# Hybrid attention layer on eight cores: a ring of four row slots, own mean squares picked by one-hot matmuls, queries in forward order copied from the key tiles

### What is the reference?

```python
h    = rms_norm(x, norm_gain)
proj = h @ w_in     # qa 512, ka 128, va 128, ga 512, qb 512, kb 512, vb 512, gb 512, fb 8
qa, ka, qb, kb = rms_norm of each head's 64 columns
ya = window_attention(qa, ka, va, sinks, rel_bias_table)   # chunks of 64: chunk c reads chunks c-1 and c
log_f = log_sigmoid(fb + b_forget)
yb = forgetting_attention(qb, kb, vb, log_f)               # causal, bias c_t - c_s, c = cumsum(log_f)
y  = concat(ya * silu(ga), yb * silu(gb))
out = x + y @ w_out
```

### What does the change do?

It does five things.

1. The ring of x's rows gets four slots; the two new ones lie where the split own rows go later.
2. Tiles 8 to 10 of the rows and the third transposed tile are no longer loaded, gained or squared. The mean squares of the rows of LOW, HIGH and OWN are picked from those of tiles 0 to 7: three matmuls with one-hot matrices, a mask and a sum over eight on DVE. The one-hot matrices and masks are a new input `picks` (128 x 408 float32, 209 KB).
3. Queries stay in forward order. Their split tiles are copied, by ACT (high) and DVE (low), out of the second halves of LOW's and HIGH's split tiles.
4. Since a DRAM window can't step backwards, `toep_row` is written 64 times to DRAM (8 x 64 x 192 values, 393 KB), and the windows step by 191 values; the host no longer reverses rows.
5. Orders: on SP, SM's halves go ahead of rows 4 to 7, and QB's load goes behind the bias round trip, which waits for the ACT copy too; on ACT, rows 6 and 7 and the copy go ahead of SM's splits; on DVE, the bias row goes ahead of QA's first split, `scale_v` goes in two groups of four behind QB's and behind A's gates, and the mean squares of the own rows go behind K0's sum; on PE, the bias product goes ahead of SM.

```diff
-        xt = place("xt", [P, 2, DM], F32, r_n)
+        xt = [place(f"xt{i}", [P, DM], F32, o) for i, o in enumerate((r_n, r_n + 4096, r_rev, r_rev + 4096))]
...
 def load_rows(i):
-                if i >= 2:
-                    sp.wait_ge(s_xsq, i - 1)
+                if i >= 4:
+                    sp.wait_ge(s_xsq, i - 3)
...
+            sp.dma_start(picks[:, :], picks_in).then_inc(s_pk, 16)
             for i in range(4):
                 load_rows(i)
-            load_w("SM", [0])
-            load_rows(4)
-            load_w("SM", [1])
-            load_rows(5)
-            load_own(REV)
-            for i in range(6, NX):
+            load_w("SM")
+            for i in range(4, NT):
                 load_rows(i)
             load_w("QA")
-            load_w("QB")
 
             sp.wait_ge(s_tbe, 1)
-            sp.dma_start(toep_dram, toep_row[:, :]).then_inc(s_toepw, 16)
+            sp.dma_start(toep_dram, toep_row[:, :].unsqueeze(1).to_broadcast([NH, CHUNK, TOEP])).then_inc(s_toepw, 16)
             sp.wait_ge(s_toepw, 16)
+            sp.wait_ge(s_own, 1)
             sp.wait_ge(s_proj, proj_no("SM"))
             for r in range(2):
                 for u in range(2):
-                    window = bass.AP(tensor=toep_dram.tensor, offset=r * TOEP, ap=[[1, CHUNK], [2 * TOEP, NP], [1, P]])
+                    window = bass.AP(tensor=toep_dram.tensor, offset=r * CHUNK * TOEP + CHUNK - 1,
+                                     ap=[[TOEP - 1, CHUNK], [2 * CHUNK * TOEP, NP], [1, P]])
                     sp.dma_start(prob_a[half_rows(r), :, u, :], window).then_inc(s_spread, 16)
+            load_w("QB")
             load_w("GA")
...
 # POOL
-            for j in range(3):
+            for j in range(2):
                 pool.wait_ge(s_xq[j], 16)
...
             pool.wait_ge(s_proj, proj_no("SM"))
+            pool.wait_ge(s_ownlo, 1)
             nc.gpsimd.memset(qa_diag[:, :, :, :], 0.0).then_inc(s_qaz, 1)
...
 # ACT
+            def gather_own_hi():
+                act.wait_ge(s_xhi, 2 * NK + 2)
+                act.wait_ge(s_xsq, NT)
+                nc.scalar.copy(own_hi[:, :, :].rearrange("p k (j c) -> p j k c", j=2),
+                               f32(kv_hi[:, :, :, CHUNK:P])).then_inc(s_own, 1)
...
             store_v(6)
+            for i in range(6, NT):
+                square_rows(i)
+            gather_own_hi()
             split_hi("SM", range(3))
             store_v(7)
             split_hi("SM", [3])
-            split_own_hi(REV)
-            for i in range(6, NT):
-                square_rows(i)
             x_root(0, slice(0, NT))
-            for j in (LOW, HIGH, REV):
-                square_rows(NT + j)
...
 # DVE
+            def gather_own_lo():
+                dve.wait_ge(s_xsq, NT)
+                dve.wait_ge(s_xlo, 2 * NK + 2)
+                nc.vector.tensor_copy(own_lo[:, :, :].rearrange("p k (j c) -> p j k c", j=2),
+                                      f32(kv_lo[:, :, :, CHUNK:P])).then_inc(s_ownlo, 1)
...
+                    dve.wait_ge(s_pick, 1)
+                    dve.wait_ge(s_pk, 16)
+                    nc.vector.tensor_tensor(picked[:, :, :], ps[:, 7, 256:256 + 3 * NT].rearrange("p (j t) -> p j t", j=3),
+                                            picks[:, 3 * P:N_PICK].rearrange("p (j t) -> p j t", j=3),
+                                            ALU.mult).then_inc(s_picked, 1)
+                    dve.wait_ge(s_picked, 1)
+                    nc.vector.tensor_reduce(x_ms[:, tiles], picked[:, :, :], AX.X, ALU.add).then_inc(s_xms, 1)
...
             split_lo("SM", [3])
-            split_own_lo(REV)
+            gather_own_lo()
             mean_squares(0, slice(0, NT))
...
+            sum_squares("K0")
             mean_squares(1, slice(NT, NX))
-            sum_squares("K0")
             scaled("K0")
             x_rstd(1, slice(NT, NX))
+            dve.wait_ge(s_tb, 1)
+            nc.vector.tensor_scalar(toep_row[:, :], ps[0:NH, 7, 0:TOEP], -1.0, None, ALU.mult).then_inc(s_tbe, 1)
             split_lo("QA", range(2))
             sum_squares("KA")
             scaled("KA")
-            for t in range(NT):
-                scale_v(t)
-
-            dve.wait_ge(s_tb, 1)
-            nc.vector.tensor_scalar(toep_row[:, :], ps[0:NH, 7, 0:TOEP], -1.0, None, ALU.mult).then_inc(s_tbe, 1)
             split_lo("QA", range(2, 4))
...
             scaled("QB")
+            for t in range(4):
+                scale_v(t)
             split_lo("GA", range(2, 4))
...
             nc.vector.tensor_tensor(g, g, rd_a.unsqueeze(2).to_broadcast([P, NH, HD]), ALU.mult).then_inc(s_ga, 1)
+            for t in range(4, NT):
+                scale_v(t)
             sum_squares("K5")
...
 # PE
             keys(0)
 
+            pe.wait_ge(s_vd, 8)
+            pe.wait_ge(s_tab, 32)
+            nc.tensor.matmul(ps[0:NH, 7, 0:TOEP], table, hot[:, :], start=True, stop=True).then_inc(s_tb, 1)
             pe.wait_ge(s_va, 7)
             pe.wait_ge(s_xlo, 2 * NK + 2)
             project(None, "SM", ps[:, 2, 0:2 * KV], kv_hi[:, 0], kv_lo[:, 0], True, False)
             project("SM", "SM", ps[:, 2, 2 * KV:4 * KV], kv_hi[:, 1], kv_lo[:, 1], False, True)
 
-            pe.wait_ge(s_tab, 32)
-            pe.wait_ge(s_vd, 8)
-            nc.tensor.matmul(ps[0:NH, 7, 0:TOEP], table, hot[:, :], start=True, stop=True).then_inc(s_tb, 1)
+            pe.wait_ge(s_pk, 16)
+            pe.wait_ge(s_xms, 1)
+            for j in (LOW, HIGH, OWN):
+                mm = nc.tensor.matmul(ps[:, 7, 256 + j * NT:256 + (j + 1) * NT], picks[:, j * P:(j + 1) * P],
+                                      x_ms[:, 0:NT], start=True, stop=True)
+            mm.then_inc(s_pick, 1)
             keys(1)
```

More of the change, by code:

```diff
@@ L61 @@
 BANK = {"SM": 2, "QA": 3, "QB": 5, "GA": 2, "GB": 6}
-LOW, HIGH, REV = 0, 1, 2
+LOW, HIGH, OWN = 0, 1, 2
+N_PICK = 3 * (P + NT)
 NX = NT + 3
@@ L159, in hybrid_layer @@
                                   for i, n in enumerate(("fbuf", "fneg", "flog", "fsum")))
+        picks = place("picks", [P, N_PICK], F32, o_q + 5120)
+        picked = place("picked", [P, 3, NT], F32, o_q + 6784)
         small = place("small", [P, 192], F32)
@@ L500, in split_own_hi @@
                     act.wait_ge(s_mask, 2)
-                hi, raw = (rev_hi[:, :, :], rev_raw[:, :, :]) if j == REV else (kv_hi[:, j, :, :], kv_raw[:, j, :, :])
-                nc.scalar.copy(hi, raw).then_inc(s_xhi, 1)
+                nc.scalar.copy(kv_hi[:, j, :, :], kv_raw[:, j, :, :]).then_inc(s_xhi, 1)
+            def gather_own_hi():
[3 more added lines that the diff above has]
+                               f32(kv_hi[:, :, :, CHUNK:P])).then_inc(s_own, 1)
             def store_v(t):
@@ L541, in root @@
                 else:
-                    x = int(name[1]) if name[0] == "K" else NT + REV
+                    x = int(name[1]) if name[0] == "K" else NT + OWN
                     last = nc.scalar.activation(rt[:, 0:NH], ss[:, 0:NH], ACT.Sqrt, bias=x_eps[:, x:x + 1])
@@ L1322, in build @@
 def build(nc, arrays):
-    names = ["x_first", "x_late", "w_f", "xqT", "x_tok", "w_main", "w_sm", "w_out", "small", "table", "one_hot"]
+    names = ["x_first", "x_late", "w_f", "x_pairs", "x_tok", "x_own", "w_main", "w_sm", "w_out", "small", "table", "one_hot",
+             "picks"]
     args = [nc.dram_tensor(n + "_in", list(arrays[n + "_in"].shape), F32, kind="ExternalInput").ap() for n in names]
-    toep_dram = nc.dram_tensor("toep_rows", (NH, TOEP), F32).ap()
+    toep_dram = nc.dram_tensor("toep_rows", (NH, CHUNK, TOEP), F32).ap()
     c_dram = nc.dram_tensor("c_rows_dram", (NH * NT, P), F32).ap()
@@ L1368 @@
         low, high = c, 2 * CORES - 1 - c
-        tiles = [np.concatenate([chunks[max(low - 1, 0)], chunks[low]]),
-                 np.concatenate([chunks[high - 1], chunks[high]]),
-                 np.concatenate([chunks[low][::-1], chunks[high][::-1]])]
-        back = np.tile(CHUNK - 1 - np.arange(CHUNK), 2)
-        place = np.stack([low * CHUNK + back, high * CHUNK + back, np.full(P, 0.0 if c else BIG)],
-                         axis=1).astype(np.float32)
+        previous, queries = (max(low - 1, 0), high - 1), (low, high)
+        tiles = [(previous[0], low), (previous[1], high), (low, high)]
+        tokens = np.stack([np.concatenate([np.arange(CHUNK) + CHUNK * n for n in t]) for t in tiles])
+        picks = (np.arange(P)[:, None, None] == tokens[None] % P).reshape(P, 3 * P)
+        tile_of = (tokens.T[:, :, None] // P == np.arange(NT)).reshape(P, 3 * NT)
+        place = np.stack([low * CHUNK + np.arange(P) % CHUNK, high * CHUNK + np.arange(P) % CHUNK,
+                          np.full(P, 0.0 if c else BIG)], axis=1).astype(np.float32)
         in_maps.append({
             **shared,
-            "xqT_in": np.stack([slices(t.T).reshape(P, DM) for t in tiles]),
-            "x_tok_in": np.concatenate([x] + tiles, axis=0),
```

(4 more changed lines are left out.)

66 lines of the change are left out of this document (35 added, 31 removed).

### What does the profiler show before the change?

One profiled execution on the slowest core, in us unless ns is written; L12 is line 12 of the kernel. 1 busy time (PEld: TensorE's weight loads), 2 busy tenths in 40 slices (PEclk: granted clock), 3 DMA queues, 4 the chain that ended last, 5 costly groups with the idle time before them and its releaser, 6 DMA issues.

```text
span 201.9 us, 2990 instructions; the slowest of 8 cores (193.5 to 201.9 us)
## 1 busy us (share of the span) xinstructions
PE 177.9 (88%) x1110; PEld 157.6 (78%) x1110; DVE 114.3 (57%) x232; ACT 113.9 (56%) x199; POOL 54.9 (27%) x37
## 2 busy tenths in 40 slices
PE   7699999999999920749999699897999999999992
PEld 7599999999988710527888488686888879899991
DVE  0568678961067002899960695899634487452322
ACT  4477568642276449725520979972099989851110
POOL 5900005500040100000005022296319912843000
PEclk9999999999999996586999999999999999999999
DMA  6999999169963693064399179999303760020002
GB/s 144 248 344 323 318 357 318 47 200 276 261 203 103 226 294 107 6 201 91 143 105 330 72 165 337 248 281 253 71 0 104 213 205 0 6 101 0 0 3 104
DMA packets 12157, 34.37 MB, mean 170 GB/s; under 512 B 1416, under 2 KB 3824, under 8 KB 10608
## 3 DMA queue, kind: packets, MB, share of 16 engines
q1 hardware_dynamic: 11856, 34.15, 57.2%
q10 hardware_dynamic: 288, 0.05, 0.2%
HBM read 33.63 MB, written 0.56 MB: 169 GB/s over the span
## 4 chain that ended last, share of the span: by engine, by line
DMA 33%; PE 29%; ACT 13%; DVE 12%; issue 4%; POOL 4%; SPq 2%; DVEq 0%; ACTq 0%
DMA kv_raw<-xqT_in 9%; DMA xt<-x_tok_in 7%; PE ps L1041 6%; PE ps L1043 6%; PE ps L1042 6%; PE ps L1262 5%; DMA w_raw<-w_main_in 5%; DMA rev_raw<-xqT_in 5%; DVE w_lo L759 5%; DMA first<-x_first_in 4%; PE ps L1037 4%; ACT xt L521 3%; DMA toep_rows<-toep_row 3%; POOL kv_raw L447 3%; ACT w_hi L517 2%
## 5 line engine op out<-in xcount | busy, mean ns | idle before, releaser
L759 DVE TENSOR_TENSOR w_lo<-w_raw,w_hi 128x1024 fp32r<-128x1024 f32 (+1 forms) x24 | 33.1, 1424 | 20.2 <-ACT w_hi L517 20.2
L1093 PE MATMUL ps<-vf_hi,hT_hi 128*128 128x256 f32 (+1 forms) x128 | 35.2, 284 | 2.1 <-DVE vf_lo L816 1.4
L1093 PE MATMUL ps<-vf_hi,hT_lo 128*128 128x256 f32 (+1 forms) x128 | 35.1, 283 | 0.0
L517 ACT CAST w_hi<-w_raw 128x1024 fp32r<-128x1024 f32 (+1 forms) x32 | 30.3, 988 | 8.4 <-DMA w_raw<-w_main_in 8.4
L1093 PE MATMUL ps<-vf_lo,hT_hi 128*128 128x256 f32 (+1 forms) x128 | 35.0, 282 | 0.0
L1093 PEld LDWEIGHTS ps<-vf_hi,hT_hi 128*128 128x128 f32 x128 | 23.6, 188 | 2.6 <-DVE vf_lo L816 1.6
L1041 PE MATMUL ps<-w_hi,hT_hi 128*128 128x512 f32 x64 | 25.3, 396 | 0.0
L1043 PE MATMUL ps<-w_hi,hT_lo 128*128 128x512 f32 x64 | 24.9, 390 | 0.0
L1042 PE MATMUL ps<-w_lo,hT_hi 128*128 128x512 f32 x64 | 24.9, 390 | 0.0
L1093 PEld LDWEIGHTS ps<-vf_hi,hT_lo 128*128 128x128 f32 x128 | 23.6, 188 | 0.0
L1093 PEld LDWEIGHTS ps<-vf_lo,hT_hi 128*128 128x128 f32 x128 | 23.6, 188 | 0.0
(11 more groups left out here) (154 smaller groups left out, 359.8 us busy)
## 6 DMA issues: line engine op xcount, KB each, us to landing
w_raw<-w_main_in SPq DMA_DIRECT2D x10, 1024.0 KB, 10.0
xt<-x_tok_in SPq DMA_DIRECT2D x11, 512.0 KB, 5.8
w_raw<-w_out_in SPq DMA_DIRECT2D x4, 1024.0 KB, 6.4
first<-x_first_in SPq DMA_DIRECT2D x7, 512.0 KB, 10.6
x_late<-x_late_in SPq DMA_DIRECT2D x2, 1024.0 KB, 16.8
h_spare<-c_rows_dram SPq DMA_DIRECT2D x8, 256.0 KB, 8.2
kv_raw<-xqT_in SPq DMA_DIRECT2D x2, 512.0 KB, 17.5
w_raw<-w_sm_in SPq DMA_DIRECT2D x2, 512.0 KB, 8.3
```

What stands on the lines that cost most here:

```text
L517: nc.scalar.copy(w_hi[SLOT[chunk]][:, ks, 0:c], w_raw[:, ks, 0:c]).then_inc(s_whi, 1)
L759: nc.vector.tensor_tensor(w_lo[s][:, ks, 0:c], w_raw[:, ks, 0:c], f32(w_hi[s][:, ks, 0:c]), ALU.subtract).then_inc(s_wlo, 1)
L1093: mm = nc.tensor.matmul(dst, (hT_hi, hT_hi, hT_lo)[term][:, t, k, :], (vf_hi, vf_lo, vf_hi)[term][:, k, cols_v], start=(k == 0 and term == ...
```

### How fast was the old version?

| | us |
|---|---|
| time, median of 3 runs | 204.46 (202.56 to 204.87) |
| time of the profiled execution | 203.94 |
| its span on core 3, first to last instruction | 201.9 |
| spans of the eight cores | 193.5 to 201.9 |
| PE busy | 177.9 (88% of the span) |
| DVE busy | 114.3 (57%) |
| ACT busy | 113.9 (56%) |
| POOL busy | 54.9 (27%) |

### Faster or slower?

Change in run time: -3.7%.

| | before | after |
|---|---|---|
| median (range) | 203.78 us (202.56 to 204.87), 4 runs | 196.32 us (195.07 to 197.1), 4 runs |
| ratio, 95% interval | 1 | 0.963 (0.9548 to 0.9712) |
| profiled execution | 203.94 us, span 201.9 | 195.07 us, span 193.3 |

What follows compares the result with a forecast made beforehand. It took PE's list plus PE's gaps, the longest 9.80 us before K0's turn, to bound the kernel. The 8.8 us won at K3's turn, with nothing changed behind it, gave 203.94 - 8.8 = 195.1; range 187 to 201.

Steps and rivals of the forecast that it cites:

- The rows and the chain to K0's turn: Row loads to K0's turn: tile 7 lands at 52.6, K0's kn at 70.3, the 9.8 us gap gone.
- The round trip: SP's queue ahead of QB: bias write 8.4 us, then 13.0 from first window to QB's first half, there at 92.2.
- Where PE waits: At QB's start on PE: a wait of 8.4 us until 94.4, behind the splits of QB's weights.
- The clock: At QB on PE: the long wait loses the clock, half pace over some 4 us costs 2.
- K3's turn: GA's arrival at 101.0 plus 18.8 and 1.6 for scale_v: turn at 121.4, 8.8 us won.
- A: Rival at the bias round trip: it is short, write 4.9, K3's turn at 113.7, time 187.4; chance 0.22.
- B: Rival at the row loads: tile 7 lands 5.7 us later and everything else too, time 200.8; chance 0.10.
- C: Rival at the bias write: it crawls over few engines; gain gone at 17.2 us, 220 with two engines; chance 0.05.

Runs made afterwards that it cites:

- e6: Changed kernel with three row tiles loaded and squared once more behind tile 7, sums unused: 203.78 us, ratio 0.9892.
- e10: Changed kernel with the row ring back at two slots: 215.94 us at low clocks, no ratio given.
- e4: Changed kernel with each bias row written 128 times instead of 64, out of the same eight partitions: 204.34 us, ratio 1.0021.
- e3: Changed kernel with the same bias bytes written out of 128 partitions instead of eight: 191.18 us, ratio 0.9357.
- e8: Changed kernel with QA's square and the copy of KA's turned keys ahead of QB's high splits on ACT: 199.9 us, ratio 0.974.
- e1: Changed kernel with QB's load ahead of the bias write on SP again: 196.59 us, ratio 0.9618.
- e9: The changed kernel itself, unedited, run again on the third chip: 207.81 us, ratio 1.0216 to the kernel before.
- e7: Changed kernel with all eight scale_v behind the forget gate's sums on DVE: 198.94 us, ratio 0.9681.
- e5: Changed kernel with the bias write out of 128 partitions and QB's first half loaded ahead of the windows: 190.84 us, ratio 0.9286.

### Why was the prediction right, and where it wasn't?

*The rows and the chain to K0's turn.* Right at its end, by two errors that cancel. Exp's arguments were forecast for 63.2 and there at 63.0; `kn` of K0 for 70.3 and ended at 70.3; the bias write for 70.8 and came at 70.67; K0's turn has no wait. e6 puts the three tiles at some 5 us and e10 the slots at 4.5 to 7.5. But square 7 was forecast for 52.6 and began at 55.34, and DVE's first split of SM, forecast for 55.5, began at 58.18: both 2.7 late. DVE's list from there to the arguments, taken over at 7.7 us, took 4.85, which made up for it. The prediction left REV's split in the sum at its own price (1.22 us in the trace of the kernel before); it became a copy of 0.69. And it said that POOL's gain pass, which goes away, was not on the path. Core 3 of the kernel before says otherwise:

```profile
58.17 2.37 POOL L447 TENSOR_TENSOR rev_raw<-rev_raw,small 128x1024 f32<-128x1024 f32 x1 [19.96 <-DMA rev_raw<-xqT_in]
...
58.70 2.39 DVE L759 TENSOR_TENSOR w_lo<-w_raw,w_hi 128x512 fp32r<-128x512 f32 x1
```

The two splits ahead of this one take 0.70 each; this one, beside POOL's pass, takes 2.39. On all eight cores of the kernel before the three splits take 2.97 to 3.60 together; on all eight of the changed kernel, without the pass, they take 1.90. No run takes the pass away by itself, so the cause is read from the traces and not tested.

*The round trip.* Its sum was 1.6 us too long; its terms missed by more, in opposite directions, and that is luck. The write took 9.95 for 8.4; from the first window to ACT's release it was 90.43 - 80.62 = 9.8 for 13.0. Together 19.8 against 21.4. The first term was taken from the windows' row, whose DRAM side and 64 target partitions are no measure of a write out of eight partitions; e4 shows that it goes with the bytes, and e3 that it goes with the number of source partitions and what comes with them. The second was the dearest of eight cores: in the kernel before this stretch took 8.75 to 13.0, in the changed kernel 8.2 to 10.3, both with two halves of weights behind the windows. Why it is cheaper is open; the windows now read separate copies of the row, and no run changes that by itself.

*Where PE waits.* The wait was forecast at QB's first matmul, 8.4 us until 94.4, behind DVE's split. It is 8.40 us until 93.32, but at K1's turn, behind ACT's copy of `kTa`. I had followed PE's list and DVE's, and not ACT's, where the copy stands behind QB's high splits. QB began at 95.38, 1.0 later than forecast, as K1's turn and the sums came behind the wait and not before it. This is the step of the mechanism that failed; e8, which puts the wait where it was forecast, is 0.6 to 3.2 us sooner at K3's turn on the cores without a stretch of 0.81, so the place may matter by that much.

*The clock.* Half pace after the gap was foreseen at 2 us. From K1's turn to QB took 95.38 - 93.32 = 2.06 us, against 1.11 at full clock in e1 (85.64 to 86.75), and QB's first three steps 1.40 for 0.70: 1.65 in all. QB ended at 101.6 for 101.8. On the other cores, where the half clock lasts longer, QB takes 7.0 to 7.7 us for the 5.6 of e1, and the whole price is 2.4 to 3.1 us. That a gap can cost the clock to the end of the kernel (e9) was not foreseen at all; neither the range, which ended at 201, nor any rival has it.

*K3's turn.* 121.62 for 121.4, but not by the way that was told. GA was to land at 101.0 and 18.8 us of ACT's and DVE's work to follow; ACT split it from 98.97 on without a wait, and it held nothing. And the 1.6 us for `scale_v` in it was wrong: PE's own list decided, with at most 0.33 us of wait before K3's turn (e7), and the prediction had itself put PE there at 121. Two paths of one length made the wrong term harmless, which is luck again.

*The rivals.* A's figure of 4.9 for the write failed, its 113.7 for K3's turn came out in e5. B's time failed, but its rows were half there: tile 7's square came 2.7 of its 5.7 us late, and SM began on PE at 60.96, on cores 3 and 4 at 61.5 and 61.8, at the edge of the 61 that was to speak for B. C's break-even was met within a microsecond by e4. A and C thus lie on one path, but not on one straight line: a longer write costs its whole length (8.0 us for 8.1 in e4), a shorter one gives back less (5.1 for 7.0 in e3), as other waits then come into play.

### What carries over to other kernels?

A DMA on an in-order queue with a wait behind it is paid by whatever transfer stands after it: list the queue's followers and put the ones that PE needs soonest ahead of the wait, or the round trip on another queue; moving only one of them (e1) hands the wait to the next. A source of a few partitions makes small traffic dear (49 GB/s here), and repeating the row over 128 partitions by a matmul that runs anyway costs almost nothing (0.59 us for 0.49 in e3). And a gap on PE has a price beyond its length, which differed between the chips here: measure a change that moves one on several. When two runs are compared by one core's rows, look at that core's granted clock first (e8).

### What did the runs show of the hardware?

- 393 KB in 768-byte pieces: 9.95 us out of eight partitions (49 GB/s and a DMA share of 0.40 while in flight), 18.05 for twice as much, 3.0 out of 128 partitions.
- The granted clock after the gap, in the changed kernel: 0.50, and 1.00 again 3.4 to 6.5 us after PE's restart. On the third chip: 0.50, then 1.00 for some 2 to 8 us, then 0.81 to the end, with means under 0.9 on at least six of the eight cores in each of six runs, and 0.99 to 1.00 in most runs there with the gap filled.
- Stretches of 0.81 come and go on pairs of cores together: in e8 cores 6 and 7 from 109 to 124 us and cores 2 and 3 from 107 to 111, while cores 0, 1, 4 and 5 are at 1.00.
- One split on DVE takes 2.39 us beside a multiplication of 2.37 us on POOL, and 0.70 without (kernel before, core 3).
- What stays open: why the third chip gives 0.81 after this gap, and mostly not after the gap of 9.80 us in the kernel before. No run varied what surrounds the restart (DMA at 442 GB/s in the 91st microsecond of the changed kernel, 229 in the 87th of before) by itself, and it wasn't tried. The 0.81 of the second chip between 20 and 50 us isn't explained either; core 3 of e5 has it from 16 us on without a half clock ahead of it. And no run tried a window that steps backwards in DRAM, for whose sake the row is written 64 times.
